# Attention in four passes of two tiles, a V ring of 12 buffers and picks chosen two heads at a time, in a hybrid encoder block with expert retrieval

### What does this kernel compute?

```python
def neighbourhood_attention(q, k, v, rpb):      # 16 rows of 64 tokens, 16 heads of 64
    def row(r):                                 # a row attends to 8 rows of keys around it
        rs = jnp.clip(r - kh // 2, 0, rows - kh)
        ...
        s = einsum(q_row, k_window) + bias
        return einsum(softmax(s), v_window)

def peer(xn, w_q, sub_keys, u, v):
    def chunk(xc):                              # 128 tokens
        q = (xc @ w_q).reshape(128, 8, 2, 128)
        s = einsum('thzd,znd->thzn', q, sub_keys)
        s1, i1 = top_k(s[:, :, 0], 16)
        s2, i2 = top_k(s[:, :, 1], 16)
        top, pos = top_k(s1 + s2 (all 256 pairs), 16)   # 8 heads x 16 = 128 picks a token
        eidx = ...                              # i1 * 128 + i2 of the pick
        act = gelu(einsum('thkd,td->thk', u[eidx], xc))
        return einsum('thk,thkd->td', softmax(top) * act, v[eidx])
...
mixed = sigmoid(gate_ssd) * (y_ssd @ w_ssd_br) + sigmoid(gate_na) * (attention @ w_na_br)
h = h + g1 * (mixed @ w_out)
n2 = modulate(h, norm2_g, sh2, sc2)
h = h + g2 * peer(n2, ...)
out = rms_norm(h, final_g)
```

### What was edited?

The eight tiles are attended to in four passes of two. The first pass, its merge and its preparation up to the first score run before the loop, the rest of that preparation in the first 24 steps, and each further pass (with the gates of its tiles where needed) is laid over the 256 steps before its tiles are due, with gaps of a few steps ahead of each kind of job. Scores are loaded and picks found for one grain (two heads) at a time, from 36 steps ahead of their use, one part every 4 steps. The ring for v rows has 12 buffers (was 8), `mix` 2 (was 4), the buffers for turned tiles 3 (was 5); the attention loads only the part of the bias that its rows use.

```diff
-    RU, RV, RI = 5, 8, 2
+    RU, RV, RI = 5, 12, 2
-    RT, RW, RG, RS, RQ, SETS = 2, 2, 2, 3, 2, 5
+    RT, RW, RG, RS, RQ, SETS, MIX = 2, 2, 2, 3, 2, 3, 2
-        mix = sb("mix", [P, 4, DM])
+        mix = sb("mix", [P, MIX, DM])
-        PASSES = (tuple(range(EARLY)), tuple(range(EARLY, TT)))
+        PASSES = tuple((t, t + 1) for t in range(0, TT, 2))
...
+        BIAS0 = [min(slot0[r] for r in rows) for rows in ROWS]
+        BIASES = [max(slot0[r] for r in rows) + NA_KH - b0 for rows, b0 in zip(ROWS, BIAS0)]
...
-        JOBS1 = attend(0) + merge(PASSES[0]) + prepare(PASSES[0][:2])
-        JOBS2 = prepare(PASSES[0][2:]) + gate(PASSES[1]) + attend(1) + merge(PASSES[1]) + prepare(PASSES[1])
-        JOBS = JOBS1 + JOBS2
+        first = attend(0) + merge(PASSES[0]) + prepare(PASSES[0])
+        FIRST2 = first.index(("score", 0, 0)) + 1
+        PASS_END = [len(first)]
+        JOBS = first
+        for p in range(1, len(PASSES)):
+            late = [t for t in PASSES[p] if t >= EARLY]
+            JOBS = JOBS + (gate(late) if late else []) + attend(p) + merge(PASSES[p]) + prepare(PASSES[p])
+            PASS_END.append(len(JOBS))
...
-        TURN_I_AT, IDXT_AT = 16, 18
+        TURN_I_AT, IDXT_AT = 14, 20
-        N2_SLOT, QS_SLOT, BACK_SLOT, OUT_SLOT = 6, 56, 10, FIN_SLOT + 8
+        N2_SLOT, BACK_SLOT, OUT_SLOT = 104, 10, FIN_SLOT + 8
-        FIRST_ROUTE, ROUTE_SLOT = -ROUTE_PARTS, 64
+        ROUTE_LEAD, ROUTE_STEP, SCORES_LEAD = 36, 4, 42
-        LANE_SLOTS = (EARLY - 1) * PICKS + QS_SLOT - 8
+        FIRST_END, PASS_MARGIN = 24, 14
+        GAP = dict(gate=3, att=5, y=4, ssd=5, mix=2, n2=4, q=1)
...
+        for p, end in enumerate(PASS_END):
+            stop = p * len(PASSES[0]) * PICKS - PASS_MARGIN if p else FIRST_END
...
+            scale = (stop - start - sum(gap.values())) / cost
...
+        for m in range(ALL_GRAINS):
+            t, g = divmod(m, GRAINS)
+            n = JOBS.index(("score", g, t))
+            at = max(m * GRAIN - SCORES_LEAD, job_slot[n] + 2 if n >= FIRST2 else -PICKS)
+            scores_at.setdefault(at, []).append((t, g))
+            start = max(m * GRAIN - ROUTE_LEAD, at + 2)
+            step = min(ROUTE_STEP, (m * GRAIN - 8 - start) // (ROUTE_PARTS - 1))
+            for part in range(ROUTE_PARTS):
+                route_at.setdefault(start + part * step, []).append((t, g, part))
```

More of the change, by code:

```diff
@@ L1184, in stage_tail @@
         s_in = [sem(f"p_in{r}") for r in range(SETS)]
-        s_xin = [sem(f"p_x{r}") for r in range(4)]
-        s_keep = [sem(f"p_keep{r}") for r in range(4)]
+        s_xin = [sem(f"p_x{r}") for r in range(MIX)]
+        s_keep = [sem(f"p_keep{r}") for r in range(MIX)]
         s_n2 = [sem(f"p_n2{r}") for r in range(RT)]
@@ L1192, in stage_tail @@
             sem("c_rinv"))
-        s_qs, s_n2in, s_back = sem("f_qs"), sem("f_n2in"), sem("f_back")
+        s_qs = [sem(f"f_qs{g}") for g in range(GRAINS)]
+        s_n2in, s_back = sem("f_n2in"), sem("f_back")
         s_u = [sem(f"f_u{i}") for i in range(RU)]
@@ L1213, in buffers @@
             nr, nk = len(ROWS[a_pass]), KEYS[a_pass]
-            for shape in ((2, nr, P), (2, nk * P), (2, nr, P), (2, 2 * nk - 1, P), (2, SLOTS, GRID_W), (2, NA_KH * GRID_W), (2, 4, P)):
+            for shape in ((2, nr, P), (2, nk * P), (2, nr, P), (2, 2 * nk - 1, P), (2, BIASES[a_pass], GRID_W), (2, NA_KH * GRID_W), (2, 4, P)):
                 n = 1
@@ L1222, in buffers @@
             return views
-        ATT = [buffers(0), buffers(1)]
+        ATT = [buffers(p) for p in range(len(PASSES))]
         def merge(tiles):
@@ L1252, in attend @@
         def attend(a_pass):
-            return [("att", a_pass, it) for it in range(PAIRS * len(ROWS[a_pass]) + 2)]
-        JOBS1 = attend(0) + merge(PASSES[0]) + prepare(PASSES[0][:2])
-        JOBS2 = prepare(PASSES[0][2:]) + gate(PASSES[1]) + attend(1) + merge(PASSES[1]) + prepare(PASSES[1])
-        JOBS = JOBS1 + JOBS2
-        UNITS_BEFORE = [0, PAIRS * len(ROWS[0])]
+            return [("open", a_pass)] + [("att", a_pass, it) for it in range(PAIRS * len(ROWS[a_pass]) + 2)]
+        first = attend(0) + merge(PASSES[0]) + prepare(PASSES[0])
[6 more added lines that the diff above has]
+            PASS_END.append(len(JOBS))
         ALL_UNITS = [PAIRS * len(rows) for rows in ROWS]
+        UNITS_BEFORE = [sum(ALL_UNITS[:p]) for p in range(len(PASSES))]
+        OPEN_AT = [JOBS.index(("open", p)) for p in range(len(PASSES))]
+        CLOSE_AT = [JOBS.index(("att", p, ALL_UNITS[p] + 1)) for p in range(len(PASSES))]
         PSUM_KINDS = ("turn", "mul", "turnq", "score")
@@ L1368, in stage_tail, with passes_between @@
                          q=lambda c: a["peer_wq"][0].rearrange("(k p) n -> p k n", p=P)[:, :, c * HALF:(c + 1) * HALF])
-        ATT2_AT = JOBS.index(("att", 1, 0))
-        ATT2_END = ATT2_AT + ALL_UNITS[1] + 2
-        last_before_att2 = max(number[n] for n in number if n < ATT2_AT)
+        last_before = [max([number[n] for n in number if n < at], default=None) for at in OPEN_AT]
+        def passes_between(n, later):
+            return [p for p in range(1, len(PASSES)) if n < OPEN_AT[p] < later]
         def load_block(sp, blk):
             first = [n for n in block_of if block_of[n] == blk][0]
[L1375 to L1380, removed]
+            if blk >= RW:
+                between = passes_between(block_last[blk - RW], first)
+                if between:
+                    sp.wait_ge(o_done, sum(ALL_UNITS[:between[-1] + 1]))
+                    for i in range(2):
+                        sp.wait_ge(s_o[i], 16 * (between[-1] + 1) * PAIRS)
+                else:
+                    sp.wait_ge(p_mm, number[block_last[blk - RW]] + 1)
             what, c = blocks[blk]
@@ L1418, in load_pair, with job_pass @@
             sp.dma_start(V[:, p % 2, nk:, :], zg_scr[3, k0 + GRID_W:k0 + GRID_W + (nk - 1) * P, cols].rearrange("(t q) n -> q t n", q=P)).then_inc(done, 16)
-            sp.dma_start(bias[:, p % 2, :, :], rpm_scr[p, :, :].rearrange("q (s k) -> q s k", s=SLOTS)).then_inc(done, 16)
+            sp.dma_start(bias[:, p % 2, :, :], rpm_scr[p, :, :].rearrange("q (s k) -> q s k", s=SLOTS)[:, BIAS0[a_pass]:BIAS0[a_pass] + BIASES[a_pass], :]).then_inc(done, 16)
         def sp_start_att(sp, a_pass):
             if a_pass:
-                sp.wait_ge(p_mm, last_before_att2 + 1)
+                sp.wait_ge(p_mm, last_before[a_pass] + 1)
             load_pair(sp, a_pass, 0)
             load_pair(sp, a_pass, 1)
+        def job_pass(n):
+            return JOBS[n][1]
         def sp_job(sp, n):
@@ L1431, in sp_job @@
                 nr = len(ROWS[a_pass])
-                if it == 0:
-                    sp_start_att(sp, a_pass)
                 u = it - 2
@@ L1449, in sp_job @@
                         sp.wait_ge(s_o[i], 16 * (a_pass + 1) * PAIRS)
[L1450 to L1454, removed]
+                    for g in [g for g in range(len(tok_kind)) if tok_kind[g][0] == "y" and tok_kind[g][1] in PASSES[a_pass]]:
                         load_tok(sp, g)
                     if a_pass:
+                        sp_gates_stored(sp, a_pass)
+                        for blk in [blk for blk in range(len(blocks)) if min(k for k in block_of if block_of[k] == blk) > n][:RW]:
+                            load_block(sp, blk)
                         for g in [g for g in range(len(gin_jobs)) if gin_jobs[g] > n][:RG]:
                             load_gin(sp, g)
+            if kind == "open":
+                sp_start_att(sp, job_pass(n))
             if kind == "load":
@@ L1464, in sp_job @@
                     first = min(k for k in block_of if block_of[k] == blk + RW)
-                    if not (n < ATT2_AT < first):
+                    if not passes_between(n, first):
                         load_block(sp, blk + RW)
@@ L1468, in sp_job @@
                     g = gin_of[n] + RG
-                    if not (n < ATT2_AT < gin_jobs[g]):
+                    if not passes_between(n, gin_jobs[g]):
                         load_gin(sp, g)
@@ L1472, in sp_job @@
                 g = tok_of[n] + RT
-                if g < len(tok_kind) and tok_kind[g][0] != "n2" and not (tok_kind[g][0] == "y" and tok_kind[g][1] in (PASSES[0][:RT] + PASSES[1][:RT])):
+                if g < len(tok_kind) and tok_kind[g][0] == "na":
                     load_tok(sp, g)
@@ L1477, in sp_job @@
                 sp.wait_ge(p_mm, number[n] + 1)
-                sp.dma_start(mix[:, t % 4, :], a["x"][0, t * P:(t + 1) * P, :]).then_inc(s_xin[t % 4], 16)
+                sp.dma_start(mix[:, t % MIX, :], a["x"][0, t * P:(t + 1) * P, :]).then_inc(s_xin[t % MIX], 16)
             if kind == "norm2":
@@ L1482, in sp_job @@
                 sp.wait_ge(p_norm, norm_no[t] + 1)
-                sp.dma_start(h_scr[rows, :], mix[:, t % 4, :]).then_inc(s_keep[t % 4], 16)
+                sp.dma_start(h_scr[rows, :], mix[:, t % MIX, :]).then_inc(s_keep[t % MIX], 16)
                 g = tok_of[n]
```

(109 more changed lines are left out.)

3 lines of the change are left out of this document (1 added, 2 removed).

### What did one profiled run look like?

How to read it: one execution, slowest core, us unless ns; L and a number is a source line. 1 busy time by engine, 2 the same in 40 slices (tenths; PEclk the granted TensorE clock), 3 DMA queues, 4 the chain that set the end, 5 groups by cost and what they waited for, 6 DMA issues and landing times. The chain is left out here.

```text
span 4656.4 us, 38692 instructions
## 1 busy us (share of the span) xinstructions
PE 2808.4 (60%) x12539; PEld 1506.7 (32%) x12539; DVE 2666.9 (57%) x5503; ACT 725.6 (16%) x1560; POOL 2146.8 (46%) x2214
## 2 busy tenths in 40 slices
PE   3989999676889476765657667833333233333333
PEld 2768877564544232233322223300000000000000
DVE  3771111995601666766764586477577587486542
ACT  3322212343411111122210011100000000000000
POOL 1000031550000255644445656667677777777775
PEclk7999999877999788988778889965665666555556
DMA  6532352014334699998989999999999999999998
GB/s 182 125 117 83 120 151 86 19 37 148 80 108 149 219 369 370 410 317 318 322 303 389 407 376 405 411 403 405 408 401 404 410 402 404 410 398 409 407 409 303
DMA packets 494102, 1349.69 MB, mean 290 GB/s; under 512 B 75816, under 2 KB 152080, under 8 KB 491856
## 3 DMA queue, kind: packets, MB, share of 16 engines
q0 software_dynamic: 298768, 1086.75, 60.9%
q1 hardware_dynamic: 195136, 260.48, 16.6%
HBM read 1281.78 MB, written 65.29 MB: 289 GB/s over the span
## 5 line engine op out<-in xcount | busy, mean ns | idle before, releaser
L2106 DVE CUSTOM_DVE_ANT_0 junkF<-ring,ps_n2F 128x1024 bf16<-128x1024 f32 x1024 | 1250.1, 1221 | 862.6 <-DMA ring<-in_peer_u,idx 795.7
L2152 PE MATMUL acc<-ring,spread 128*32 128x512 f32 x4096 | 793.3, 915 | 1236.9 <-DMA ring<-in_peer_v,idxT 1236.8
L1941 POOL DMA_INDIRECT ring<-in_peer_u,idx x1024 | 976.8, 954 | 1019.4 <-DVE idx L2036 484.4
L1934 POOL DMA_INDIRECT ring<-in_peer_v,idxT x1024 | 979.4, 956 | 589.0 <-issue 304.5
L2152 PEld LDWEIGHTS acc<-ring,spread 128*32 128x32 f32 x4096 | 158.5, 144 | 1769.4 <-issue 1768.7
L1543 PE MATMUL ps_l<-lane 128*128 128x512 f32 x1536 | 706.8, 614 | 30.5 <-DMA lane<-n_scr 21.3
L1543 PEld LDWEIGHTS ps_l<-lane 128*128 128x128 f32 x1536 | 294.8, 198 | 419.9 <-issue 408.7
L693 POOL MEMSET colmask<- 128x64 f32 x1 | 0.2, 156 | 489.0 <-POOLq L583 489.0
L635 DVE TENSOR_TENSOR w_z_lo<-w_z,w_z_hi 128x512 fp32r<-128x512 f32 x64 | 41.4, 690 | 214.6 <-ACT w_z_hi L610 162.5
L546 PE MATMUL ps_z<-w_z_hi,n_hi 128*128 128x512 f32 x384 | 152.5, 397 | 8.9 <-DVE w_z_lo L635 8.9
L546 PE MATMUL ps_z<-w_z_lo,n_hi 128*128 128x512 f32 x384 | 152.2, 396 | 0.0
(11 more groups left out here) (294 smaller groups left out, 4381.8 us busy)
## 6 DMA issues: line engine op xcount, KB each, us to landing
lane<-in_peer_wq SPq DMA_DIRECT2D x12, 2048.0 KB, 13.9
adaB<-in_w_ada SPq DMA_DIRECT2D x16, 1024.0 KB, 5.4
w_z<-in_w_in SPq DMA_DIRECT2D x16, 1024.0 KB, 6.3
ring<-in_peer_u,idx POOLq DMA_INDIRECT x1024, 8.8
ring<-in_peer_v,idxT POOLq DMA_INDIRECT x1024, 8.8
zg_scr<-staged SPq DMA_DIRECT2D x48, 256.0 KB, 2.0
lane<-in_w_out SPq DMA_DIRECT2D x6, 2048.0 KB, 8.4
ada<-in_w_ada SPq DMA_DIRECT2D x8, 1024.0 KB, 21.3
```

Of the source, the lines that this page charges most:

```text
L1934: pool.indirect_dma_start(v_rows[:, nv % RV, :], None, a["peer_v"][0], bass.IndirectOffsetOnAxis(ap=idxT[:, m % 2, col:col + 1], axis=0)). ...
L1941: pool.indirect_dma_start(u_rows[:, n % RU, :], None, a["peer_u"][0], bass.IndirectOffsetOnAxis(ap=idx[:, i % RI, j:j + 1], axis=0)).then_ ...
L2106: nc.vector.tensor_tensor_reduce(out=junk[:, :], in0=u_rows[:, n % RU, :], in1=ps_n[:, :], scale=1.0, scalar=0.0, op0=ALU.mult, op1=ALU.ad ...
L2152: last = nc.tensor.matmul(acc[q * QUAD:(q + 1) * QUAD, cols], spread[:, c0:c0 + QUAD], v_rows[:, nv % RV, cols], start=(g == 0 and b == 0) ...
```

### What were the times without the change?

| | |
|---|---|
| time, median of 3 runs (lowest, highest) | 4655.38 us (4649.5, 4658.34) |
| the profiled execution's own time | 4658.09 us |
| its span | 4656.4 us |
| PE busy, share of the span | 2808.4 us, 60% |
| DVE busy | 2666.9 us, 57% |
| POOL busy | 2146.8 us, 46% |
| ACT busy | 725.6 us, 16% |
| mean granted TensorE clock | 0.779 of full speed |
| moved by DMA | 1349.69 MB, mean 290 GB/s |
| chain that ended last | DMA 20%, DVE 11%, POOL 10%, issue 6%, PE 2% of the span |

### What was predicted before the run?

The prediction took the expert loop's start and its bytes at the DMA rate (405 GB/s where saturated) as the bound: 4655 − 195 (start) + 170 (bytes) − 100 (rate) = 4530 us, range 4445 to 4630.

### What happened to the run time?

The kernel now needs 2.4% more time.

| | before | after |
|---|---|---|
| time, median | 4655.43 us (8 runs) | 4768.59 us (8 runs, 4760.91 to 4771.98) |
| ratio to before | | 1.0241, 95% interval 1.023 to 1.0252 |
| first gather of the expert loop | 1558.4 us | 1386.5 us |
| loop, first gather to end | 3098 us | 3389 us |
| moved in the loop | 1179.8 MB | 1248.8 MB |

The change makes the kernel slower by 113 us (119 us between the two profiled executions, of 4656.4 and 4775.8 us). The last three lines are worked out from the trace: the GB/s of each 20 us window from the first gather to the end are summed to the bytes moved, the bytes are divided by the 405 GB/s of the undisturbed loop, and what is left of the loop's length is the time lost. The first gather comes 172 us earlier; the bytes cost 170 us more; the time lost grows by 121 us.

The account below looks back on a forecast made before the run.

Parts of the forecast that it names:

- the rate: Expert loop: work spread over twice as many steps, small pick portions and 12 v buffers take back 80 to 110 us.
- The start: Before the expert loop: first gather about 195 us earlier, by less attention (87 us), merge (68 us) and preparation (45 us).
- The bytes: Expert loop: some 70 MB more, from weights read again, attention loads and merges, costing 170 us at 405 GB/s.
- The way to the other side: Expert loop: three attention passes keep the low rate, mean near 379 GB/s, end 4650 to 4690 us; slower 0.11.

### Why was the prediction wrong?

The prediction was 4530 us, faster; the kernel takes 4768.6 us and is slower by 2.4%.

**The main cause of the outcome.** A pass of two tiles has four rows a pair of heads instead of eight, and with two buffers the loads of a pair are then issued two attention iterations ahead of their use instead of six. Under the gathers they took 20 to 28 us from first issue to first use. In the three passes in the loop TensorE waits for every pair from the third on, 18 pairs and 322.9 us (before, with one pass in the loop, 4 pairs and 64.1 us); with the first pair of each pass it is 359.5 us against 88.0 us before. VectorE behind it waits 295.3 us (84.1 us before), frees no buffer of u, and with 5 of them the gathers stop, up to 23 us at a time, and the DMA engines run empty. With a third buffer for these loads, and two v buffers given up to make room, the kernel takes 4517.5 us instead of 4768.6; giving up the two v buffers alone it takes 4774.6 us. The waits that the third buffer removes thus cost 251 us: about 227 us in the loop (3389 to 3163 us) and 36 us before it, less some 11 us by which the single profiled executions differ from the medians.

**The step that failed** is the rate: "The same kinds of work are now spread over twice as many steps, ... so I take 80 to 110 us of that back". The time lost against 405 GB/s grew by 121 us, from 185 to 306 us. The step took attention's low rate (315 GB/s) for an effect of crowding that more steps would thin out, and priced no wait for a pair's loads. The trace before already showed such waits: in the pass inside its loop TensorE waited 23.8 us for the bias of the first pair and 13.7 to 20.6 us for that of four others. What the change did was not to lengthen these waits (16.0 us a pair before, 17.9 us after) but to multiply them: three passes in the loop instead of one, each with six pairs behind its second, and a lead of two iterations, too short for every one. What crowding can have cost is bounded by the kernel with the third buffer, whose attention is laid over as few steps: it loses 79 us in the whole loop, and some 22 us of that in the second and third attention pass of the loop. With two buffers and the attention laid over 3.4 steps an iteration instead of 1.9, the loss falls to 177 us and the time to 4644.6 us; the same two iterations then last longer, yet all 18 pairs still wait.

**The start** was forecast 195 us earlier (the three savings named, 87, 68 and 45 us, add up to 200) and came 172 us earlier. Merge and preparation saved 75 and 50 us (forecast 68 and 45), attention only 47 us (forecast 87), by the same cause: with a wait for each pair from the third on, a row took 4.2 us instead of 2.65. With the third buffer the start is 208 us earlier, so the forecast is within 13 us for a kernel without this wait.

**The bytes** were right. The forecast was 70 MB and 170 us; measured are 69.0 MB (1248.8 − 1179.8), and 170 us at 405 GB/s. The price is shown as well: with 34.9 MB of weights left out the kernel took 4682.1 us in one run, 86.5 us less, and 34.9 MB at 405 GB/s are 86 us.

**The way to the other side** was named, that the attention passes each keep the low rate, but priced at 4650 to 4690 us: it took the mean rate of the loop before (379 GB/s) to hold, where it fell to 368. With what the trace after shows in place of each term, the sum is 4656.4 − 172 + 170 + 121 = 4775 us, the profiled span. That it adds up shows nothing, since the last term is what the other two leave over; the run with a third buffer shows what it is made of.

**The plan itself was not the fault.** With the third buffer the time lost is 79 us, 106 less than before the change, and the kernel stands at 0.9697 of the time before. That is the 80 to 110 us that the prediction took back, but not for its reasons alone: the kernel before lost 90 of its 185 us in its attention pass, with waits of the same kind. How much came from the timely loads, the spreading, the smaller portions of picks or the longer v ring was not taken apart.

### What carries over to other kernels?

When a loop is cut into shorter rounds, count the lead of each prefetch again in time, not in buffers: two buffers of 8 iterations with a pipeline of 2 leave 6 iterations, two of 4 leave 2; here these two lasted 5.5 us in the pair shown, and its loads 27 us. For a side job woven into a stream of transfers, ask whether an in-order engine that frees the stream's buffers can be made to wait for it: here that left the DMA engines with nothing to move for 10 us in the pair shown. And where the transfers are the bound, price added bytes at the measured rate of the saturated stretch; here 34.9 MB fewer gave 86.5 us against 86 us by that rate, in one run of a kernel whose runs spread over 11 us.

### What did the runs show of the hardware?

A small load takes far longer under a saturated stream than beside half-idle DMA engines. In the kernel after, a bias load of 352 KB landed in 4.6 us (median) in the pass before the loop, where DMA moved 132 GB/s on the mean, and in 20.1 us in the loop; the loads of 256 KB in the loop took 20.9 us. The first line is from the DMA view of 1080 to 1222 us, the others from that of 1360 to 4700 us:

```profile
ring<-rpm_scr SPq DMA_DIRECT2D x8, 352.0 KB, 4.6
...
lane<-rpm_scr SPq DMA_DIRECT2D x16, 256.0 KB, 20.9
...
lane<-rpm_scr SPq DMA_DIRECT2D x8, 352.0 KB, 20.1
```

The issue alone is held too: 0.5 us in the pass before the loop, in the loop 6.5 us in the median and up to 9.6 us, as these lines of that source line show (duration in ns, min/median/max):

```profile
L1433 SPq DMA_DIRECT2D lane<-rpm_scr x24: 734/6545/9616, 1453.8 to 3510.3; - x24
L1433 SPq DMA_DIRECT2D ring<-rpm_scr x8: 464/486/486, 1083.3 to 1206.8; - x8
```

The Trainium skill, SBUF — State Buffer, section The DMA setup-cost knee, gives a transfer as about 2 us plus its bytes at 436 GB/s; an estimate by that page is 2.8 us for 352 KB. The section does not speak of a queue under load: the 4.6 us before the loop are within 2 us of the estimate, the 20.1 us in the loop are seven times it, and there the measured figure decides. Whether the long issue is the queue filling up or the order of descriptors was not tried.
